# Hyena layer of a diffusion backbone: x0 as the last input tiles, both first-half transforms among the tiles, and sums, gates and low parts moved from GpSimd to the Vector engine

## The diff under test

The x0 tiles come last. The filter's stages are pulled forward by two or three tiles. The forward transforms, butterflies and products of units 0 and 1 (the first half of the channels, both streams) run among tiles 8 to 11. Unit 1's odd spectra live in v_conv in place of conv. Of the convolution that follows the tiles, units 2 and 3 have their forward transform there, and all four have their inverse there. GpSimd does nothing in it any more: the sums, the gates and the low parts are Vector instructions, in the order shown.

```diff
-        TILES += [("b_w_in", _j, 0, KT, TW * t, TW) for t in range(4)]
         for _t in range(4):
             TILES += [x1 tile _t, v tile _t]
...
+        TILES += [("b_w_in", _j, 0, KT, TW * t, TW) for t in range(4)]
...
PE, after tile t:
-                        if t == 8:
-                            turn_x1v(0)
-                        if t == 9:
-                            forward(0, 0)
-                        if t == 10:
-                            forward(0, 1)
-                            turn_x1v(1)
+                        if t in (7, 9, 11):
+                            turn_x1v((t - 7) // 2)
+                        if t in (8, 10):
+                            forward(t // 2 - 4, 0)
+                            forward(t // 2 - 4, 1)
PE, long_conv:
-                spectra(1)
+                spectra(2)
                 inverse(0)
-                turn_x1v(2)
-                spectra(2)
                 turn_x1v(3)
+                spectra(3)
                 inverse(1)
-                spectra(3)
                 inverse(2)
                 inverse(3)
...
ACT, tile t:
-                    if t in (9, 10):
-                        odd_part(0, t - 9)
                     if t in (8, 10):
-                        turned((t - 8) // 2)
+                        odd_part(t // 2 - 4, 0)
+                        odd_part(t // 2 - 4, 1)
+                    if t in (7, 9, 11):
+                        turned((t - 7) // 2)
...
DVE, tile t:
-                    if t == 9:
-                        butterflies(0, 0)
-                    if t == 10:
-                        butterflies(0, 1)
-                        products(0)
+                    if t in (8, 10):
+                        butterflies(t // 2 - 4, 0)
+                        butterflies(t // 2 - 4, 1)
+                    if t >= 8:
+                        products(t // 2 - 4, t % 2)
DVE, products(w, b), once for b = 0 and 1:
+                if w >= 2 and b == 0:
                     dve.wait_ge(c_inv, w - 1)
...
+                dve.wait_ge(c_prod, n + 3)
+                tt(y_re, y_re, re, ALU.subtract).then_inc(c_y, 1)
+                dve.wait_ge(c_prod, n + 4)
+                tt(y_im, y_im, im, ALU.add).then_inc(c_y, 1)
DVE, long_conv:
-                for w in range(4):
-                    if w < 3:
-                        butterflies(w + 1, 0)
-                        butterflies(w + 1, 1)
-                        products(w + 1)
-                    skip(w)
+                for w in (2, 3):
+                    butterflies(w, 0)
+                    butterflies(w, 1)
+                    products(w, 0)
+                    products(w, 1)
+                    if w == 3:
+                        low(0)
+                    skip(w - 2)
+                    gate(w - 2)
+                skip(2)
+                gate(2)
+                low(1)
+                skip(3)
+                gate(3)
+                low(2)
+                low(3)
POOL, long_conv:
-                y(0)
-                for w in range(4):
-                    if w < 3:
-                        y(w + 1)
-                    gate(w)
```

More of the change, by code:

```diff
@@ L254, in build @@
         (BA,) = region(("bias_attn", [P, D], 4 * 10 * TOK))
-        (BH,) = region(("bias_hyena", [P, D], 4 * 14 * TOK))
+        (BH,) = region(("bias_hyena", [P, D], 4 * 6 * TOK))
         (GA,) = region(("gate_attn", [P, 2, 4, TW], 4 * 16 * TOK))
@@ L411, in f_bank @@
         def f_bank(w, j):
-            return bank[j + 4 if w == 0 else j]
+            return bank[j + 4 if w < 2 else j]
         def spectrum(w, j):
-            return XS[:, j, :] if w % 2 == 0 else (CV, SQ)[j % 2][:, j // 2, :]
+            return XS[:, j, :] if w % 2 == 0 else (VC, SQ)[j % 2][:, j // 2, :]
         def x_bank(h, b):
@@ L1003, in filter_stage @@
                            stop=True).then_inc(f_mm, 1)
[L1004 to L1013, removed]
+                elif t < 5:
+                    for x in (2 * t - 6, 2 * t - 5):
+                        tt, hf = divmod(x, 2)
+                        pe.wait_ge(f_sin, 3)
+                        if x >= 2:
+                            pe.wait_ge(f_h, x - 1)
+                        for d in range(2):
+                            ps = slice(FW * d, FW * d + FW)
+                            last = mm(bank[6 - 2 * hf + d], FA[ps, 1, tt:SEQ:2], W4[ps, hf * 512:(hf + 1) * 512],
+                                      start=True, stop=True)
+                        last.then_inc(f_mm, 1)
                 else:
-                    for pair in ((0, 1), (2,), (3,), (), ())[t - 7]:
+                    for pair in {5: (0, 1), 6: (2, 3)}.get(t, ()):
                         hf, im = divmod(pair, 2)
@@ L1018, in filter_stage @@
                         if pair >= 2:
-                            pe.wait_ge(f_sev, 2 if pair == 2 else 6)
+                            pe.wait_ge(f_sev, 2 * pair - 2)
                         for e in range(2):
-                            last = mm(bank[(4 if pair == 1 else 6) + e], DF[:, e, im * P:(im + 1) * P],
+                            last = mm(bank[6 - 2 * im + e], DF[:, e, im * P:(im + 1) * P],
                                       (HD if im else HS)[:, e, hf * 512:(hf + 1) * 512], start=True, stop=True)
@@ L1027, in turn_x1v @@
                 hf, st = divmod(w, 2)
-                pe.wait_ge(z_conv, 2 * KT if hf == 0 else 3 * KT)
+                pe.wait_ge(z_conv, KT if hf == 0 else 2 * KT)
                 if w == 0:
-                    pe.wait_ge(f_sev, 4)
+                    pe.wait_ge(f_sev, 8)
                 else:
                     pe.wait_ge(c_vt, 2 * w)
-                if w == 1:
-                    pe.wait_ge(c_fly, 2)
+                if w in (1, 2):
+                    pe.wait_ge(c_fly, 4 * w - 2)
                 for e in range(2):
@@ L1043, in forward @@
                 pe.wait_ge(c_vt, 2 * w + 2)
-                if w == 0 and im:
-                    pe.wait_ge(f_sev, 8)
-                if w == 1 and not im:
+                if w == 1 and im:
+                    pe.wait_ge(c_fly, 4)
+                if w == 2 and not im:
                     pe.wait_ge(*released(PAIR0["in", 1] + 10))
-                if w == 1 and im:
+                if w == 2 and im:
                     pe.wait_ge(z_evac, 3 * KT)
-                if w >= 2:
-                    pe.wait_ge(c_fly, 4 * w - 2 + 2 * im)
+                if w == 3:
+                    pe.wait_ge(c_fly, 10 + 2 * im)
                 for e in range(2):
@@ L1060, in inverse @@
                         pe.wait_ge(tab_in, TAB_AT[1] + 16)
+                        pe.wait_ge(c_fly, 8)
                     else:
@@ L1395, in hyena_in @@
                         bias_hi(1)
-                    if t == 10:
+                    if t == 11:
                         act.wait_ge(b_lo, 1)
@@ L1400, in hyena_in @@
                         c = 2 * t + m
-                        if t < 4:
-                            cm, dst = c, X0[:, c, :]
+                        if t >= 8:
+                            cm, dst = c - 16, X0[:, c - 16, :]
                         else:
-                            s, isv = divmod(t - 4, 2)
+                            s, isv = divmod(t, 2)
                             cm = (8 + 8 * isv) + 2 * s + m
@@ L1416, in hyena_in @@
                         f(FA[0:w, (t + 1) % 2, :], FT[0:w, 0, :], ACT.Sin).then_inc(f_sin, 1)
-                    for pair in {7: (0, 1), 8: (2,), 9: (3,)}.get(t, ()):
+                    for pair in {5: (0, 1), 6: (2, 3)}.get(t, ()):
                         hf, im = divmod(pair, 2)
                         act.wait_ge(f_spec, pair + 1)
-                        f(BF[:, 2 * im + 1, hf * 512:(hf + 1) * 512], bank[(4 if pair == 1 else 6) + 1], ACT.Copy).then_inc(f_odd, 1)
-                    if t in (9, 10):
-                        odd_part(0, t - 9)
+                        f(BF[:, 2 * im + 1, hf * 512:(hf + 1) * 512], bank[7 - 2 * im], ACT.Copy).then_inc(f_odd, 1)
                     if t in (8, 10):
-                        turned((t - 8) // 2)
+                        odd_part(t // 2 - 4, 0)
+                        odd_part(t // 2 - 4, 1)
+                    if t in (7, 9, 11):
+                        turned((t - 7) // 2)
             def odd_part(w, im):
@@ L1447, in part @@
                           ACT.Copy).then_inc(c_hi, 1)
-                for w in range(1, 4):
-                    odd_part(w, 0)
-                    odd_part(w, 1)
-                    if w < 3:
[L1453 to L1456, removed]
+                odd_part(2, 0)
+                odd_part(2, 1)
+                turned(3)
+                odd_part(3, 0)
+                odd_part(3, 1)
+                for w in range(4):
                     part(w)
@@ L1835, in hyena_in @@
                                   ALU.mult, ALU.add)
-                        if t >= 4 and isv:
+                        if t < 8 and isv:
                             link(ins)
```

(69 more changed lines are left out.)

## What the kernel has to compute

```python
def _hyena_mixer(h, w_in, b_in, conv_w, conv_b, ..., skip, w_out, b_out):
    u = _dwconv(h @ w_in + b_in, conv_w, conv_b)      # width 3
    x0, x1, v = jnp.split(u, 3, axis=-1)
    h_fwd, h_bwd = _hyena_filter(...)                 # small sine MLP, decay
    v = _bidir_long_conv(v * x1, h_fwd, h_bwd, skip)  # by FFT
    return (v * x0) @ w_out + b_out

def _bidir_long_conv(u, h_fwd, h_bwd, skip):
    n = 2 * u.shape[1]
    filt = jnp.concatenate([h_fwd, zeros, h_bwd[:0:-1]], axis=0)
    y = irfft(rfft(u, n=n) * rfft(filt, n=n), n=n)[:, :l]
    return y + u * skip
```

## Where the time went without the edit

| what | value |
|---|---|
| time, median of 3 | 2221.39 us (2218.87 to 2221.44) |
| profiled execution | 2223.46 us, span 2221.6 us |
| TensorE (PE) busy | 96% of the span |
| VectorE (DVE), ScalarE (ACT), GpSimd (POOL) busy | 66%, 40%, 10% |
| 690 to 808 us (input tiles): PE busy | 118.00 of 118.00 us |
| 808 to 872 us (convolution, start of the output): PE busy | 49.61 of 64.00 us |
| longest waits of 640 to 920 us for GpSimd's sums, on PE | 13.1 us in 3 waits |
| one evacuation of a projected tile half by ACT (L1409), mean | 677 ns |
| one copy of a turned half by ACT (L1439), mean | 590 to 597 ns |
| GpSimd's sums (L2008, L2010), mean by form | 1263 to 2001 ns |

### Profiler output for the unedited kernel

How to read it: one execution, slowest core, us unless ns; L and a number is a source line. 1 busy time by engine, 2 the same in 40 slices (tenths; PEclk the granted TensorE clock), 3 DMA queues, 4 the chain that set the end, 5 groups by cost and what they waited for, 6 DMA issues and landing times.

```text
span 2221.6 us, 28536 instructions
## 1 busy us (share of the span) xinstructions
PE 2135.8 (96%) x11576; PEld 1746.2 (79%) x11576; DVE 1455.9 (66%) x2187; ACT 889.9 (40%) x1345; POOL 229.6 (10%) x253
## 2 busy tenths in 40 slices
PE   6999999999999998999999998999999999998998
PEld 4767888888787766988888796588888878868986
DVE  3426658887756686567877656855787875556554
ACT  3336443332244332533331245844333224355543
POOL 0000011110010036011110001101111100100110
PEclk9999999999999999999999999999999999999999
DMA  9550335546532211245546531022555563214554
GB/s 317 191 182 9 114 114 161 167 150 218 198 119 95 86 57 59 85 134 158 171 148 228 176 106 58 21 88 94 161 161 170 192 206 112 78 50 148 172 189 142
DMA packets 224680, 304.44 MB, mean 137 GB/s; under 512 B 6738, under 2 KB 153243, under 8 KB 224422
## 3 DMA queue, kind: packets, MB, share of 16 engines
q1 hardware_dynamic: 220541, 290.11, 40.1%
q0 software_dynamic: 3600, 12.35, 1.7%
q10 hardware_dynamic: 409, 0.16, 0.0%
HBM read 301.48 MB, written 1.11 MB: 136 GB/s over the span
## 4 chain that ended last, share of the span: by engine, by line
PE 80%; DVE 9%; ACT 4%; DMA 3%; POOL 1%; issue 1%; SPq 0%; ACTq 0%; DVEq 0%; POOLq 0%
PE lo L654 16%; PE lo L655 16%; PE lo L656 16%; PE lo L720 4%; PE lo L721 4%; PE lo L722 4%; PE hi L720 2%; PE hi L722 2%; PE hi L721 2%; DVE w_lo L1510 2%; ACT w_hi L1148 2%; PE lo L951 2%; DMA w_raw<-in_ffn_w_down 1%; PE modp L620 1%; PE stat L720 1%
## 5 line engine op out<-in xcount | busy, mean ns | idle before, releaser
L654 PE MATMUL lo<-u_hi,w_hi 128*128 128x512 f32 (+1 forms) x2016 | 717.9, 356 | 6.5 <-DVE w_lo L1510 4.5
L655 PE MATMUL lo<-u_lo,w_hi 128*128 128x512 f32 (+1 forms) x2016 | 705.3, 350 | 0.0
L656 PE MATMUL lo<-u_hi,w_lo 128*128 128x512 f32 (+1 forms) x2016 | 704.9, 350 | 0.0
L1510 DVE TENSOR_TENSOR w_lo<-w_raw,w_hi 128x2048 fp32r<-128x2048 f32 (+1 forms) x182 | 408.2, 2244 | 340.0 <-ACT w_hi L1148 338.6
L1148 ACT ACTIVATE w_hi<-w_raw 128x2048 fp32r<-128x2048 f32 (+1 forms) x182 | 339.7, 1867 | 484.7 <-DMA w_raw<-in_ffn_w_down 261.3
L654 PEld LDWEIGHTS lo<-u_hi,w_hi 128*128 128x128 f32 x2016 | 382.8, 190 | 71.5 <-issue 17.0
L656 PEld LDWEIGHTS lo<-u_hi,w_lo 128*128 128x128 f32 x2016 | 382.6, 190 | 50.0
L655 PEld LDWEIGHTS lo<-u_lo,w_hi 128*128 128x128 f32 x2016 | 383.0, 190 | 48.4 <-issue 0.7
L1527 DVE SCALAR_TENSOR_TENSOR mod_acc<-mod_raw,silu_c,mod_acc 128x512 f32<-128x512 f32 x504 | 394.6, 849 | 8.4 <-DMA mod_raw<-in_mod_w 8.4
L2072 POOL TENSOR_TENSOR mid_lo<-conv,mid_hi 128x512 fp32r<-128x512 f32 (+1 forms) x88 | 117.7, 1358 | 1057.6 <-ACT mid_hi L1489 1057.6
L720 PE MATMUL lo<-w_hi,mid_hi 128*128 128x512 f32 x374 | 147.5, 394 | 3.9 <-DVE u_raw L1601 3.0
(11 more groups left out here) (359 smaller groups left out, 2733.1 us busy)
## 6 DMA issues: line engine op xcount, KB each, us to landing
w_raw<-in_ffn_w_up SPq DMA_DIRECT2D x88, 1024.0 KB, 5.1
mod_raw<-in_mod_w SPq DMA_DIRECT2D x144, 512.0 KB, 4.0
w_raw<-in_ffn_w_down SPq DMA_DIRECT2D x40, 1024.0 KB, 5.1
mod_unit<-in_mod_w SPq DMA_DIRECT2D x24, 1024.0 KB, 6.5
w_raw<-in_a_w_qkv SPq DMA_DIRECT2D x12, 1024.0 KB, 5.8
w_raw<-in_b_w_in SPq DMA_DIRECT2D x12, 1024.0 KB, 5.1
w_raw<-in_a_w_out SPq DMA_DIRECT2D x8, 1024.0 KB, 5.1
w_raw<-in_ffn_w_down SPq DMA_DIRECT2D x8, 512.0 KB, 3.6
```

The lines of the kernel that those rows point to most:

```text
L654: mm(o, h3[:, k, c], x, start=(first and k == 0), stop=False)
L655: mm(o, h3[:, k, c], y, start=False, stop=False)
L656: ins = mm(o, l3[:, k, c], x, start=False, stop=(last and k == nr - 1))
L1510: tt(WL[:, n % 3, 0:words], RAW[:, n % 3, 0:words], WH[:, n % 3, 0:words].bitcast(F32), ALU.subtract).then_inc(lo_ready, 1)
```

## Timing with the edit

New time over old: 1.0038, so close to no change.

| | before | after |
|---|---|---|
| time, median | 2220.79 us (2218.87 to 2221.44, 4 runs) | 2229.68 us (2226.70 to 2231.89, 4 runs) |
| ratio | | 1.0038, 95% interval 1.0026 to 1.0050 |
| profiled execution, span | 2223.46, 2221.6 us | 2226.70, 2224.7 us |
| busy PE, DVE, POOL | 2135.8, 1455.9, 229.6 us | 2134.6, 1459.5, 175.9 us |

The change made the kernel slower by 0.38%. Over the whole run GpSimd was busy for 53.7 us less, Vector for only 3.6 us more, and TensorE has the same work as before. The loss lies in the stretch from the last input tile to the first output product: TensorE idled for 20.3 us of it (63.16 less 42.88 busy), against 14.4 before (57.68 less 43.28).

What follows compares the result with a forecast made beforehand. TensorE is full during the input tiles, so only the stretch to the first output product and work pushed into tiles count: 3.6 + 8.0 + 51 + 2.2 = 65 us against 57.7, 7 longer, less 1; 2227.5 us, between 2222.5 and 2232.

Steps and rivals of the forecast that it cites:

- The chain: After forward(2), before the first output product: four inverses, two product sets, three skips and low(0) run serially, 51 us.
- overlaps at the seams: Allowance on the summed stretch up to the first output product: 1 us taken off.
- The start: After the last tile: turned data waits behind ScalarE's passes and two copies; forward(2) starts 4.4 us later, ends at 8.0.
- The lower clock: At inverse(2): a wait of about 11 us brings the lower clock back, 9.41 in place of 7.17, 2.2 us more.
- The tiles: Among input tiles that leave no gap: unit 1's forward transform makes their end come 3.6 us later.
- The sum: Tile delay plus stretch to the first output product: 3.6 + 8.0 + 51 + 2.2 = 65 us against 57.7, 7 longer.
- The other way that the prediction named: After the last tile: clock stays up, second half unwaited, taking away 2.2 and 4.4 us; about 2221.5 us, no own chance.
- Vector in the tiles: During the input tiles: Vector work is at most about 12 us per tile, so tiles should stay hidden.

## Afterwards

### Why the prediction was right, and what its sum had wrong

**The cause.** The forecast was 6 us slower, 2227.5 us; 2229.68 were measured, 0.38% slower (0.26 to 0.50%). The main cause is Vector's order in the long convolution: skip(w-2), which frees the PSUM banks for the next inverse, stands behind the twelve products and sums of unit w, which that inverse does not read. So TensorE and Vector take turns: inverse(0), 7.57 us of products and sums, 1.6 us of skip, inverse(1), and so on. With the one skip line moved ahead of the products, and nothing else, the kernel took 2218.03 us, 0.19% faster than before the change (0.09 to 0.28%). In its trace the stretch from the last input tile to the first output product went from 63.2 to 48.2 us; before the change it was 57.7. Vector's busy time in it was the same, 38 us. That trace is of the fastest of ten executions, so the 15 us are not an average; the medians of the two kernels, from two sets of runs, differ by 11.7 us.

**The chain.** The prediction added four inverses, two sets of products and sums, three skips and a low part one behind another, 51 us, and saw that the rest of the work was the same. The trace has that strand, piece by piece: 7.57 us for a set (7.7 forecast), 1.58 to 1.67 for a skip (1.9), 1.34 for low(0) (1.4). Apart from the clock, start and strand came 1.2 us shorter than forecast, mostly for the three skips (4.8 us in place of 5.7); the prediction had taken 1 us off for overlaps at the seams, which is not what the trace shows. The start was right too: unit 2's forward transform ended at 815.39, 7.9 us after the tiles (8.0 forecast), since its copies wait behind ScalarE's passes over the last tile.

**The lower clock: mis-sized.** The prediction charged it to one inverse, 2.2 us, behind the longest gap. Two inverses paid: 9.87 us after a gap of 3.98 us and 9.85 after one of 10.66, against 7.15 for the last one, together 5.4 us. With products of no use put into those two gaps both took 7.14 us and the kernel 2225.49 us, so idling was the reason. Even so that kernel was 0.15% slower than before the change (0.06 to 0.24%): the clock is the smaller part of what the order costs. The Trainium skill, "TensorE: Matmul & The Clock Gate", Part 1, says that the slow clock is the default and activity lifts it; the trace agrees, with 0.50 where each of the two inverses begins and 1.00 before it ends.

**The tiles: mis-sized the other way.** The forecast put the end of the tiles 3.6 us later, for unit 1's forward transform. It came 1.3 us later (807.47 against 806.15). From the third filter stage to the end the two traces took 116.2 us (690.00 to 806.15) and 118.7 us (688.74 to 807.47), 2.6 us more. The starts of the tile products on either side of the work put between them tell why (an estimate from the two traces; no run tried it alone). Unit 1's forward transform holds the tiles up by 3.5 us, as forecast, but the filter's sixteen products for its taps, now in two groups of eight in place of four of four, by 4.3 us in place of 5.1. The prediction left that saving of 0.8 us out. The other 1.3 us lie before the third stage: from 675 to 680 us the granted clock was 0.50 in the trace before and 0.67 in the one after.

**The sum.** The stretch with what was pushed into the tiles was to grow by 7 us, and it grew by 6.8. That the two are so near is partly luck: three errors, +3.2 us for the clock, -2.3 for the tiles and -1.2 for the start and the strand, nearly cancelled, and 1.3 of the 2.3 are the clock ahead of the third filter stage, which the change does not explain. The other way that the prediction named, with the clock up and no wait after the last tile, was not what happened: forward(2) waited 3.11 us and two inverses were slow. Its time was also put wrong by a little, since the forecast less 2.2 and 4.4 us is 2220.9 and not 2221.5.

**Vector in the tiles.** That Vector's added work would hide there was right: from 690 to 808 us TensorE was busy for all 118.00 us, as before the change.

**Who does the sums.** That the loss comes from taking work off GpSimd would have been the other reading. With the sums alone back on GpSimd, Vector's order kept, the kernel took 2231.18 us, with the changed kernel's ratio to before, 1.0038. Two Vector products beside GpSimd's sums took 1.75 us each in place of 0.60 to 0.69. The Trainium skill, "SBUF — State Buffer", section "SBUF: two separate sides", says that an instruction of either engine can hold their shared ports alone until it ends; the trace agrees, as each of the two ended 0.55 us after the sum beside it (sums of 1.64 and 1.71 us). The gates and low parts were not put back alone; but with the skip moved ahead they are still on Vector, and that kernel is faster than the one before.

**The rest of the total.** The traces give 6.8 us, or 8.1 without the 1.3 us of clock ahead of the third filter stage; the medians differ by 8.9, with an interval of 5.8 to 11.1 (0.26 and 0.50% of 2220.79). What is left is within it and no cause is claimed for it.

### What to carry to other kernels

When work moves to another engine's queue, write down for each wait which instruction ends it and what stands ahead of that one in its queue: an instruction that frees a buffer for a busy engine goes ahead of work that only a later step reads. Where the trace shows the granted clock falling around a gap, count TensorE's idle time twice, once as the wait and once as the slow instructions that follow it.

### What was not expected of the hardware

A gap of 3.36 us before the change left the inverse behind it at 7.17 us, while one of 2.61 us in the kernel with the skip first was followed by 8.83 us and one of 3.98 in the changed kernel by 9.87. The length of the last gap alone does not tell whether the clock falls. Nor do the gaps ahead of it: gaps of 3.1 and 0.7 us lay earlier in the latter two, but 0.69 and 2.98 us in the kernel before. With the skip first, the granted clock was still 1.00 in the gap (834 to 836 us) and 0.60 behind it (836 to 840 us), when TensorE was busy again. A last case is the kernel with the filled gaps, where the forward transform behind a gap of 3.12 us took 5.40 us, and 3.70 in the changed kernel behind 3.11 us. What decides it stays open.
